# Two of the four first weight pieces issued from ScalarE's queue instead of SyncE's

**Trace summary.** One profiled execution on the slowest core, in us unless ns is written; L12 is line 12 of the kernel. 1 busy time (PEld: TensorE's weight loads), 2 busy tenths in 40 slices (PEclk: granted clock), 3 DMA queues, 4 the chain that ended last, 5 costly groups with the idle time before them and its releaser, 6 DMA issues.

```text
span 554.1 us, 4086 instructions; the slowest of 8 cores (550.7 to 554.1 us)
## 1 busy us (share of the span) xinstructions
PE 390.9 (71%) x1126; PEld 185.7 (34%) x1126; DVE 305.9 (55%) x925; ACT 164.0 (30%) x480; POOL 130.1 (23%) x145
## 2 busy tenths in 40 slices
PE   3349976988897999655763866496477639666762
PEld 1246552468852444212221322132132214122220
DVE  1850858869434394467437635834763494334345
ACT  1000270022105454234223433332433243323220
POOL 5000000004302455222422333142224214320001
PEclk9999997999996899997999899699979978999998
DMA  7999999999999999999999999999999999999981
GB/s 226 338 328 321 324 341 325 332 342 340 334 335 323 340 347 342 344 342 313 343 339 342 337 339 331 332 341 339 345 339 341 329 339 339 340 341 337 337 306 39
DMA packets 25911, 180.33 MB, mean 325 GB/s; under 512 B 3480, under 2 KB 3864, under 8 KB 5024
## 3 DMA queue, kind: packets, MB, share of 16 engines
q0 software_dynamic: 18672, 134.24, 71.1%
q1 hardware_dynamic: 7056, 45.70, 24.9%
q10 hardware_dynamic: 160, 0.13, 0.1%
HBM read 179.53 MB, written 0.52 MB: 325 GB/s over the span
## 4 chain that ended last, share of the span: by engine, by line
DMA 62%; PE 19%; issue 11%; DVE 4%; ACT 2%; POOL 0%; POOLq 0%; SPq 0%; DVEq 0%
DMA w_in_then_mix_then_wpq<-in_uv_dram,expert_u 49%; DMA w_ada_pieces<-in_w_ada_dram 13%; PE ps L532 6%; PE ps L519 5%; PE ps L479 3%; PE ps L387 2%; DVE early L589 2%; PE ps L380 1%; DVE w_in_then_mix_then_wpq L747 1%; PE ps L527 1%; PE ps L395 1%; ACT peer_qT L275 1%; ACT diag L275 1%; DVE early L581 0%; ACT weight L275 0%
## 5 line engine op out<-in xcount | busy, mean ns | idle before, releaser
L532 PE MATMUL ps<-w_in_then_mix_then_wpq,diag 128*128 128x512 f32 x156 | 76.1, 614 | 35.3 <-ACT diag L275 35.3
L747 DVE SCALAR_TENSOR_TENSOR w_in_then_mix_then_wpq<-w_in_then_mix_then_wpq,ps 128x1024 f32<-128x1024 f32 x39 | 47.6, 1221 | 71.9 <-DMA w_in_then_mix_then_wpq<-in_uv_dram,expert_u 71.9
L532 PE MATMUL ps<-w_out_then_wpq,diag 128*128 128x512 f32 x116 | 60.6, 652 | 37.0 <-ACT diag L275 36.9
L346 ACT ACTIVATE act_u<-hid 128x1 f32<-128x1 f32 x128 | 25.8, 201 | 202.1 <-DVE w_in_then_mix_then_wpq L747 70.6
L532 PE MATMUL ps<-w_ada_pieces,diag 128*128 128x512 f32 x112 | 58.7, 676 | 32.1 <-ACT diag L275 32.1
L532 PE MATMUL ps<-early,diag 128*128 128x512 f32 x128 | 61.1, 623 | 11.8 <-ACT diag L275 11.8
L747 DVE SCALAR_TENSOR_TENSOR early<-early,ps 128x1024 f32<-128x1024 f32 x32 | 38.8, 1221 | 47.7 <-DMA early<-in_uv_dram,expert_u 47.7
L747 DVE SCALAR_TENSOR_TENSOR w_out_then_wpq<-w_out_then_wpq,ps 128x1024 f32<-128x1024 f32 x29 | 35.3, 1221 | 45.9 <-DMA w_out_then_wpq<-in_uv_dram,expert_u 45.9
L275 ACT ACTIVATE diag<-const,weight 128x128 f32<-128x128 f32 x128 | 51.5, 403 | 15.6 <-PE ps L532 11.8
L532 PEld LDWEIGHTS ps<-w_in_then_mix_then_wpq,diag 128*128 128x128 f32 x156 | 26.9, 189 | 84.2 <-ACT diag L275 62.9
L268 POOL DMA_INDIRECT w_in_then_mix_then_wpq<-in_uv_dram,expert_u x38 | 35.6, 937 | 64.6 <-PE ps L532 63.3
(11 more groups left out here) (137 smaller groups left out, 404.2 us busy)
## 6 DMA issues: line engine op xcount, KB each, us to landing
w_ada_pieces<-in_w_ada_dram SPq DMA_DIRECT2D x24, 1024.0 KB, 12.8
w_in_then_mix_then_wpq<-in_w_pq_dram SPq DMA_DIRECT2D x5, 1024.0 KB, 15.5
w_out_then_wpq<-in_w_out_dram SPq DMA_DIRECT2D x2, 2048.0 KB, 36.8
w_in_then_mix_then_wpq<-in_w_qkv_dram SPq DMA_DIRECT2D x4, 768.0 KB, 17.2
w_out_then_wpq<-in_w_pq_dram SPq DMA_DIRECT2D x3, 1024.0 KB, 25.6
w_in_then_mix_then_wpq<-in_w_pin_dram SPq DMA_DIRECT2D x1, 2048.0 KB, 25.2
early<-in_xT_dram SPq DMA_DIRECT2D x1, 1024.0 KB, 12.3
mix_const<-in_mix_const_dram SPq DMA_DIRECT2D x1, 704.0 KB, 24.8
```

The costliest lines, as they stand in the source:

```text
L346: nc.scalar.activation(act_u[:, k:k + 1], hid[:, k:k + 1], ACT.Gelu).then_inc(gelu_done, 1)
L532: return mm(bank(2 + half), diag[:, k % 4, :], slot[:, D + half * NB:D + (half + 1) * NB], start=(k == 0), stop=(k == STEPS - 1))
L747: V.scalar_tensor_tensor(u, u, 1.0, bank(0, 2), ALU.mult, ALU.mult, accum_out=hid[:, k:k + 1]).then_inc(hid_ready, 1)
```

**Starting point.**

| what | value |
|---|---|
| time, median of 3 runs | 563.58 us (559.08 to 565.36) |
| span of the profiled execution, slowest of 8 cores | 554.1 us |
| spans of the 8 cores | 550.7 to 554.1 us |
| TensorE busy | 390.9 us (71%) |
| VectorE busy | 305.9 us (55%) |
| ScalarE busy | 164.0 us (30%) |
| bytes moved by DMA | 180.33 MB, mean 325 GB/s |
| slices with the DMA engines at least 90% busy | 37 of 40 |
| chain that ended last | DMA 62%, PE 19%, issue 11% |

**Computes.**

```python
mod = jax.nn.silu(c) @ w_ada[l] + b_ada[l]
shift1, scale1, gate1, shift2, scale2, gate2 = [m[:, None, :] for m in jnp.split(mod, 6, axis=-1)]
h = x * (1.0 + scale1) + shift1
proj = h @ w_in[l]
...  # window attention and pooling over proj -> attn, pool
mix = jnp.concatenate([attn, pool], axis=-1) @ w_out[l]
x = layer_norm(DEEPNORM_ALPHA * x + (1.0 + gate1) * mix, ln1_g[l], ln1_b[l])
h2 = x * (1.0 + scale2) + shift2
y = peer_ffn(h2, w_pq[l], peer_k1[l], peer_k2[l], peer_u[l], peer_v[l])  # 8 heads x 16 experts a token, gathered
x = layer_norm(DEEPNORM_ALPHA * x + (1.0 + gate2) * y, ln2_g[l], ln2_b[l])
```

**Modification.** SyncE issues only the first half of SCALE1's pieces. ScalarE's queue issues the other half, as its first work, ahead of `const` and `rows`. The buffers, semaphores and the users of the pieces stay the same.

```diff
             sp.dma_start(c_col[:, :], d["c"]).then_inc(c_in, 16)
-            load_kind(SCALE1)
+            load_kind(SCALE1, 0, PIECES // 2)
             load_kind(SHIFT1)
...
         @block.scalar
         def _(act):
             copy = lambda dst, src, scale=1.0: nc.scalar.activation(dst, src, ACT.Copy, scale=scale)
+            for n in range(PIECES // 2, PIECES):
+                act.dma_start(wada[:, n, :, :], d["w_ada"][SCALE1, n]).then_inc(ada_in[n], 16)
             act.dma_start(const[:, :], d["const"]).then_inc(head_in, 16)
             act.dma_start(rows[:, :], d["rows"]).then_inc(head_in, 16)
             act.wait_ge(c_in, 16)
```

**Forecast.** The prediction took the kernel to be bound by its transfers: minus 0.5 to 2 us for earlier flow, plus 0 to 2 us for idle DMA engines, about minus 0.5 us, giving 563.0 us, range 559.0 to 567.0.

**Effect.** The edit cost 1.2% of the run time.

The changed kernel takes 566.03 us (median of 4 runs, 563.88 to 570.03) against 561.33 us for the kernel before (4 runs, 558.08 to 565.36): a ratio of 1.0117, 95% interval 1.0066 to 1.0167. It is slower by about 1.2%. Medians and ranges here are of all runs, while ratios and their intervals leave out the few slow ones, so a ratio is not always the quotient of two medians.

What follows compares the result with a forecast made beforehand.

Steps and rivals of the forecast that it cites:

- the kernel is bound by its transfers: Whole kernel: DMA engines 90% or more busy almost to the end; change pays only if bytes flow sooner, costs if engines idle.
- the hole before 4.2 us: Kernel start: nothing moves until 4.0 us, full rate from 4.2; ScalarE's piece starts there, 0.5 to 2 us earlier flow.
- the first piece would land at 11 to 12 us: First weight: four pieces in flight from two queues, so the first lands later than 9.60 us, at 11 to 12 us.
- the engines would run short for 1 to 2 us around 16 to 20 us: Next weight: its pieces go out up to 2 us later, so DMA engines may lack work for 1 to 2 us.
- the late constants would be absorbed: TensorE's row sums move from 8.57 to about 16 us, ending at 23 to 24; later column sums absorb that.
- The strongest way to the other side, 570 us: First two weights: interleaving delays every piece, some 6 us never made good, 570 us; slower by over 1% given 0.06.

**Why the prediction was wrong.**

The prediction was 563.0 us and no real change; the kernel became slower by 1.2%, from 561.33 to 566.03 us. The main cause: the weight piece that is needed first lands behind the one that is needed third, and the DMA engines then run dry. ScalarE's queue, whose first work the third and fourth piece now are, issues at 0.72 us; SyncE's piece follows at 1.16 us, behind a small transfer. By 4 us ScalarE's queue had moved 0.69 MB on the profiled core and SyncE's under 0.01. SyncE's piece moved its first bytes at 4.5 to 7 us over the 8 cores, when nearly all of ScalarE's first 1.05 MB was through; only then did the two share. The third piece landed at 7.0 to 7.9 us on the four cores where that is recorded. VectorE takes the pieces in the order of their numbers, so it stood still until 14.2 to 15.5 us (8.2 to 9.6 before). It also frees the buffer for the next weight, so the DMA share fell to 0.71 to 0.77 in 12 to 22 us, from 1.0. A kernel with a single queue for the pieces that only issues the third and fourth piece ahead of the first two loses 0.80% (0.50 to 1.09) beside the change's 0.92% (0.57 to 1.28) on the same chip.

Point by point:

- **That the kernel is bound by its transfers, so that only idle DMA engines cost.** Right. By 33 us the median core had moved 9.62 MB before and 8.41 MB after; at 337 GB/s the difference of 1.2 MB is 3.6 us. When both kernels were run again on one chip, 10 and 19 times, the cores with an undisturbed clock (0.92 or more) became 4.55 us longer.
- **That the queue of ScalarE would start in the hole before 4.2 us and win 0.5 to 2 us.** Right in size, for a short while: 184 instead of 82 GB/s in the first 5 us on the profiled core, 0.5 MB or 1.5 us; 155 instead of 102 GB/s on the mean of the eight cores, 0.27 MB or 0.8 us, of which 0.07 MB were left by 12 us. The bytes won were of pieces not yet wanted. The hole itself was read too long: bytes moved until 3.0 us in the kernel before, and only 3.0 to 4.0 us was empty.
- **That the first piece would land at 11 to 12 us.** This is the step that failed. It counted with four pieces in flight at once and gave neither queue a lead; but ScalarE's first piece went through nearly whole ahead of SyncE's, and VectorE took up the first piece at 14.2 to 15.5 us. With it the cost, put at 0 to 2 us in the sum and set off against the gain, was too small: the net loss was 4.7 us. With the two constants put back in front, ScalarE's pieces went out at 1.78 us, after SyncE's first; SyncE's piece then went through ahead of ScalarE's, was taken up at 8.3 to 9.3 us, and the ratio to the kernel before was 1.0004 (0.9969 to 1.0038), though the pieces still came over two queues.
- **That the engines would run short for 1 to 2 us around 16 to 20 us.** The mechanism is right and the size is off, as it follows from the step before: the idle shares in 12 to 33 us add up to some 4 us (0.25 of 10 us and 0.13 of 11 us, at the median). VectorE needs 2.6 us a piece and had seven of the first two weights to work off from 18 us on; it did so without a rest on the profiled core, until 37.4 us. The next weight's last piece could be issued only near 27 us instead of 22 us. All cores ran short from 12 us on, most of them until 33 us (share 0.83 to 0.97 in 22 to 33 us).
- **That the late constants would be absorbed.** Right, though they came later than said: row sums at 22.3 us and not 16. With the constants alone held back, row sums at 28.2 us, the ratio was 0.999 (0.9963 to 1.0017).
- **The strongest way to the other side, 570 us**, named this mechanism: interleaving delays the pieces and the hole is never made good. It was priced high (the kernel took 566 us) and given too small a chance; that it pointed the right way does not mend the forecast, which leaned on the first piece landing at 11 to 12 us.

With 3 MB of another weight issued ahead of the second modulation weight, to fill the gap that the change had opened, the DMA engines were busy from 12 to 33 us, but the ratio was still 1.0036 (1.0009 to 1.0064), and the shortage came back at 60 to 100 us (share 0.90 to 0.94). Whether that is the price of the late first piece or of the second weight, which this edit puts off, is not shown.

Two sections of one page of the Trainium skill bear on this. DMA: Bandwidth & Descriptors, Queues, rings and completion order, says that each DMA engine takes its queues in turn, packet by packet. The trace agrees for 8 to 12 us, where the two queues moved 0.62 and 0.61 MB. Before that the change fits it when packets are counted: by 5 us SyncE's queue had moved the 144 small packets of `c` on the profiled core, and ScalarE's 112 packets of 8 KB. The kernel with the constants in front does not fit it: ScalarE's queue was done with the constants by 4 us, and yet its piece, issued at 1.78 us, did not move before SyncE's first was nearly through, after 6 us. Why is open. The page's section Issuing engines are not separate DMA queues says that issuing from several engines saves only the issue time. Here an issue of a piece took about 0.4 us. The kernel with a single queue in turned order agrees that the second queue itself isn't what counts. The placing of the pieces is: it gave the profiled core 0.5 MB in the first 5 us and left it 0.9 MB behind by 33 us.

What stays open is the rest, some 0.2 to 0.5 points of the 0.9 to 1.2%. It goes with a lower clock. In the first comparison all 4 runs of the change had cores with a mean granted clock of about 0.90 or less; in the repeated one 8 of 10 had, and 8 of 10 with the single queue in turned order, against 7 of 19 of the kernel before. Such cores took 3 to 4 us more than the others. The traces show where: a second gap in the DMA stream. In the three profiled executions with such cores (the change twice, the single queue in turned order once) the DMA share of all ten of them in 180 to 190 us was 0.41 to 0.88, and that of the other fourteen cores 0.96 to 1.00, as on every core of the kernel before (0.99 or 1.00). On the profiled core of the change this gap was larger than the first one: 2.0 MB or 5.9 us, against 0.9 MB or 2.6 us by 33 us. That TensorE, at 0.81 of its clock from 160 to 180 us on all ten, freed the buffers late is the likely reason, not shown.

That the change itself brings the lower clock about is an argument from the counts, not shown. On the chip used for the other kernels 4 of 31 runs of the kernel before had such cores, and 2 of 10 with the gap filled, where VectorE also started at 14.5 to 16.7 us.

**What to carry to other kernels.**

Before you split the first loads over two queues, ask which piece is used first and which queue gets its piece moving first. Here the unwanted piece was issued 0.44 us earlier and had nothing in front of it, while the wanted one stood behind a 4 KB transfer; that put the wanted one some 6 us back. Which of the two mattered is not told apart. Where a consumer also frees the buffers that feed the stream, a late first piece is not a latency paid once, but a gap in a saturated stream; count it in bytes not moved. If a second queue has idle microseconds at the start, it could carry the piece that is needed first; no run here tried that. With its pieces kept behind the first-needed one it did no harm, and brought no gain either (ratios 1.0004 and 1.0013).

**What the runs showed of the hardware that was not expected.**

The lower granted clock comes in pairs of cores. In one run of the change cores 0 and 1 had 0.889 while cores 2 and 3 had 0.931 to 0.933, and the two had spans of 562.6 to 562.9 us against 556.0 to 557.4 us. The trace of core 5 after the change shows what such a mean is made of: clocks between 0.58 and 0.87 from 140 to 200 us, and then, with TensorE busy all the time, 0.81 in every 10 us from 200 to 260 us. The first two of these lines are 180 to 190 us, before and after, where the DMA stream breaks; at 200 us, with the clock still at 0.81, it is full again.

```profile
180.00:190.00 10.00, 10.00 (x21) 4.31 (x20) 3.95 (x8) 4.30 (x17) 3.83 (x5) 0.82 1.00 338
```

```profile
180.00:190.00 10.00, 10.00 (x18) 3.69 (x16) 3.69 (x6) 2.05 (x2) 3.59 (x4) 0.73 0.41 138
...
200.00:210.00 10.00, 10.00 (x20) 4.25 (x20) 9.44 (x69) 3.94 (x15) 4.68 (x5) 0.81 1.00 336
```

The kernel before, in 190 to 250 us on the same core, had a granted clock of 1.00, the full 2.4 GHz. The Trainium skill, TensorE: Matmul & The Clock Gate, Part 1, has a peak-current limit that takes a whole die to 13/16 of the clock, 0.8125. The level of 0.81 agrees. That it takes a whole die does not: in the profiled execution of the repeated comparison cores 6 and 7 had 0.81 in every 10 us from 130 to 180 us, while cores 4 and 5 of the same die had 1.00 up to 170 us. The measurement decides.

The 4 KB of `c` on SyncE's queue are 144 packets, all under 512 B. In the kernel before they were through by 3.0 us on core 5, and so were the first 0.07 MB of the piece behind them; `c` landed 2.6 us after its issue. With the change SyncE's queue had moved the same 144 packets and nothing else by 5.0 us, while ScalarE's moved 0.92 MB in packets of 8 KB, and `c` landed after 3.6 us (5.0 us on core 0). ScalarE's piece, with nothing in front of it and issued at 0.72 us, moved its first bytes by 1.8 us, 1 us later. So a small transfer ahead of a large one may be part of what held the wanted piece back; no run takes it away.
